# Compressed branch and block gates run between the units of q, k and v

**Profile.** One profiled execution on the slowest core, in us unless ns is written; L12 is line 12 of the kernel. 1 busy time (PEld: TensorE's weight loads), 2 busy tenths in 40 slices (PEclk: granted clock), 3 DMA queues, 4 the chain that ended last, 5 costly groups with the idle time before them and its releaser, 6 DMA issues.

```text
span 2923.1 us, 33800 instructions
## 1 busy us (share of the span) xinstructions
PE 2858.3 (98%) x13586; PEld 2282.5 (78%) x13586; DVE 1254.6 (43%) x2039; ACT 1156.1 (40%) x1817; POOL 1110.9 (38%) x506
## 2 busy tenths in 40 slices
PE   8999989899999999999999999999999899999999
PEld 6888867777777887888887777888887567888887
DVE  4333244354555246333334435433337555533323
ACT  4232233355654453322224544332235455332323
POOL 3444433022224524444432213444443333444443
PEclk9999999899999999999999999999999999999999
DMA  4443232122212312222321112223322242222322
GB/s 146 152 137 125 93 111 87 51 82 78 83 65 101 114 61 93 95 100 97 109 83 58 58 51 80 94 101 105 107 86 87 81 129 94 94 101 95 118 91 80
DMA packets 83364, 275.55 MB, mean 94 GB/s; under 512 B 14183, under 2 KB 20583, under 8 KB 82568
## 3 DMA queue, kind: packets, MB, share of 16 engines
q1 hardware_dynamic: 73292, 257.10, 25.7%
q0 software_dynamic: 9440, 15.16, 1.5%
q10 hardware_dynamic: 476, 1.12, 0.1%
HBM read 271.13 MB, written 10.58 MB: 96 GB/s over the span
## 4 chain that ended last, share of the span: by engine, by line
PE 89%; DVE 6%; ACT 3%; issue 1%; DMA 1%; SPq 0%; POOL 0%; DVEq 0%; ACTq 0%
PE bank L442 20%; PE bank L443 20%; PE bank L444 20%; PE bank L597 5%; PE bank L601 5%; PE bank L599 5%; PE bank L624 1%; PE bank L829 1%; PE bank L663 1%; PE bank L651 1%; DVE tmp L1620 1%; PE bank L798 1%; PE bank L968 1%; DMA raw<-in_w 1%; PE bank L859 1%
## 5 line engine op out<-in xcount | busy, mean ns | idle before, releaser
L2178 POOL TENSOR_TENSOR w_lo<-raw,w_hi 128x1024 fp32r<-128x1024 f32 (+1 forms) x423 | 1073.5, 2541 | 1656.6 <-ACT w_hi L1119 1656.6
L1119 ACT ACTIVATE w_hi<-raw 128x1024 fp32r<-128x1024 f32 (+1 forms) x424 | 469.5, 1108 | 1267.2 <-PE bank L444 1133.8
L442 PE MATMUL bank<-a_hi,w_hi 128*128 128x512 f32 x1760 | 696.4, 396 | 19.5 <-DVE a_lo L1602 7.2
L444 PE MATMUL bank<-a_lo,w_hi 128*128 128x512 f32 x1760 | 686.9, 390 | 0.0
L443 PE MATMUL bank<-a_hi,w_lo 128*128 128x512 f32 x1760 | 686.9, 390 | 0.0
L442 PEld LDWEIGHTS bank<-a_hi,w_hi 128*128 128x128 f32 x1760 | 331.7, 188 | 101.1 <-issue 12.2
L443 PEld LDWEIGHTS bank<-a_hi,w_lo 128*128 128x128 f32 x1760 | 331.6, 188 | 71.9 <-issue 4.5
L444 PEld LDWEIGHTS bank<-a_lo,w_hi 128*128 128x128 f32 x1760 | 331.6, 188 | 69.2
L597 PE MATMUL bank<-a_hi,w_hi 128*128 128x512 f32 x704 | 284.7, 404 | 1.9 <-issue 0.8
L601 PE MATMUL bank<-a_lo,w_hi 128*128 128x512 f32 x704 | 282.2, 401 | 0.0
L599 PE MATMUL bank<-a_hi,w_lo 128*128 128x512 f32 x704 | 277.2, 394 | 0.0
(11 more groups left out here) (314 smaller groups left out, 3475.1 us busy)
## 6 DMA issues: line engine op xcount, KB each, us to landing
raw<-in_w SPq DMA_DIRECT2D x360, 512.0 KB, 3.4
raw<-in_w SPq DMA_DIRECT2D x64, 704.0 KB, 4.0
bias_rows<-bias_table POOLq DMA_DIRECT2D x4, 2048.0 KB, 29.4
strip<-bias_rows SPq DMA_DIRECT2D x16, 448.0 KB, 4.2
cw<-in_cw POOLq DMA_DIRECT2D x4, 1024.0 KB, 5.5
terms<-forget_cumsum SPq DMA_DIRECT2D x8, 512.0 KB, 8.0
terms<-forget_cumsum SPq DMA_DIRECT2D x8, 384.0 KB, 6.7
x<-in_x_t SPq DMA_DIRECT2D x4, 512.0 KB, 7.6
```

The costliest lines, as they stand in the source:

```text
L442: mm(dst, high[:, w], hi[:, kbase + b], start=start and b == 0, stop=False)
L444: last = mm(dst, high[:, w], lo[:, kbase + b], start=False, stop=stop and b == nk - 1)
L1119: act(w_hi[v % 3][:, 0:nk * P], raw[v % 5][:, 0:nk * P], ACT.Copy).then_inc(sem("w_hi_ready"), 1)
L2178: eng.tensor_tensor(w_lo[v % 5][:, 0:nk * P], raw[v % 5][:, 0:nk * P], w_hi[v % 3][:, 0:nk * P].bitcast(F32), ALU.subtract).then_inc(sem(" ...
```

**Timings so far.**

| what | value |
|---|---|
| median of three runs | 2926.3 us |
| profiled execution: its own time, and its span | 2924.95 us, 2923.1 us |
| TensorE busy | 2858.3 us (98%) |
| TensorE weight loads | 2282.5 us (78%) |
| VectorE busy | 1254.6 us (43%) |
| ScalarE busy | 1156.1 us (40%) |
| GpSimd busy | 1110.9 us (38%) |
| chain that ended last | TensorE 89%, VectorE 6%, ScalarE 3% |

**Reference program.**

```python
def compress(kv, pe, w1, w2):        # (B,S,G,hd) -> (B,Nc,G,hd), 31 blocks of 32 positions, stride 16
    ...
    blocks = blocks + pe[None, None, :, None, :]
    ...
    return jax.nn.silu(flat @ w1) @ w2
...
q, kv, nsa_g, conv_in, q_mem, merge_g = jnp.split(h @ w_in, split_points, axis=-1)
q = rmsnorm(q.reshape(b, s, N_HEADS, HEAD_DIM), q_norm_g)
kc, vc, ks, vs, kw, vw = [t.reshape(b, s, N_KV_GROUPS, HEAD_DIM) for t in jnp.split(kv, 6, axis=-1)]
k_cmp = rmsnorm(compress(kc, cmp_pe_k, cmp_w1_k, cmp_w2_k), k_norm_g)
v_cmp = compress(vc, cmp_pe_v, cmp_w1_v, cmp_w2_v)
gates = jax.nn.sigmoid(nsa_g.astype(jnp.float32)).astype(x.dtype).reshape(b, s, N_HEADS, 3)
o_nsa = nsa_attention(q, k_cmp, v_cmp, rmsnorm(ks, k_norm_g), vs, rmsnorm(kw, k_norm_g), vw,
                      gates, rel_bias)
```

**Change tried.** The order of the 20 units changes: the four compressed tiles come first, then two selected keys, one q tile, two window keys, two selected values, the other q tiles, and the window values; the weight blocks are stored in that order. Between these units TensorE runs the hidden layers of the compressed branch, its second layers, and the gates. The gates are computed with the 48 gate columns as stationary operand and 512 positions moving, and after the sigmoid they are turned by four transposes. The positions are added by two operations per branch in place of 16. The last turned value tile moves into the first step of the attention.

```diff
+        gates_t = raw_t[0][0:48, :]
...
         tiles = {
-            "qkv0": [("norm", q_t[:, c, :], negq[:, 0:1], "mean_head", 1) for c in range(8)]
-            + [("cc", cc, 0, 0), ("cc", cc, 0, 1), ("cc", cc, 1, 0), ("cc", cc, 1, 1)]
+            "qkv0": [("cc", cc, 0, 0), ("cc", cc, 0, 1), ("cc", cc, 1, 0), ("cc", cc, 1, 1)]
             + [("norm", kk[:, c, :], vcol("kn"), "mean_head", 1) for c in range(2)]
+            + [("norm", q_t[:, 0, :], negq[:, 0:1], "mean_head", 1)]
+            + [("norm", kk[:, 2 + c, :], vcol("kn"), "mean_head", 1) for c in range(2)]
             + [("v", vtok[:, 0], c) for c in range(2)]
-            + [("norm", kk[:, 2 + c, :], vcol("kn"), "mean_head", 1) for c in range(2)]
+            + [("norm", q_t[:, c, :], negq[:, 0:1], "mean_head", 1) for c in range(1, 8)]
             + [("v", vtok[:, 1], c) for c in range(2)],
...
+        block_norms = [t for t, tile in enumerate(tiles["qkv0"]) if tile[0] == "norm"]
+        block_turns = [bank[6], bank[7], bank[7], bank[5]]
...
+            def block_qkv():
+                u, tk = U0["qkv0"], taken0["qkv0"]
+                def project_tile(t):
+                    eng.wait_ge(sem("tile_taken"), tk + t - 3)
+                    unit(u + t, 0, bank[t % 4][:, :], a_hi, a_lo, K8,
+                         parts=split_base["mix_norm"] if t == 0 else None).then_inc(sem("unit_done"), 1)
...
+                def hidden(kv):
                     eng.wait_ge(sem("xc_ready"), kv + 1)
+                    if kv == 1:
+                        eng.wait_ge(sem("kcmp_done"), 2)
                     for half in range(2):
                         eng.wait_ge(sem(f"cw1_in{half}"), 16 * kv + 16)
                         for ht in range(2):
...
                             for j in range(8):
...
+                                last = mm(bank[6 + ht][:, 0:4 * NCMP], cw1[half][:, j, ht * P:(ht + 1) * P],
+                                          xc[:, 8 * half + j], start=half == 0 and j == 0, stop=half == 1 and j == 7)
                         last.then_inc(sem("cw1_used"), 1)
...
+                def key_raw():
+                    eng.wait_ge(sem("chid_ready"), 2)
+                    eng.wait_ge(sem("cw2_in"), 16)
+                    for par in range(2):
+                        for ht in range(2):
+                            last = mm(bank[6][64 * par:64 * par + 64, 0:2 * NCMP], cw2[:, 0, ht, :],
+                                      chid[:, ht, par::2, :], start=ht == 0, stop=ht == 1)
+                    last.then_inc(sem("kcmp_raw"), 1)
...
+                def value_raw():
+                    eng.wait_ge(sem("chid_ready"), 4)
+                    for g in range(4):
+                        for ht in range(2):
+                            last = mm(bank[6 + g % 2][32 * (g % 2):32 * (g % 2) + NCMP, g // 2 * HD:(g // 2 + 1) * HD],
+                                      chid[:, ht, g, :], cw2[:, 1, ht, :], start=ht == 0, stop=ht == 1)
+                    last.then_inc(sem("vcmp_raw"), 1)
+                def gate_raw():
+                    eng.wait_ge(sem("wg_split"), 1)
+                    eng.wait_ge(sem("vcmp_done"), 2)
+                    for b in range(NCH):
+                        w = slice(b * 48, (b + 1) * 48)
+                        mm(bank[7][0:48, :], wg_hi[:, w], a_hi[:, b], start=b == 0, stop=False)
+                        mm(bank[7][0:48, :], wg_lo[:, w], a_hi[:, b], start=False, stop=False)
+                        last = mm(bank[7][0:48, :], wg_hi[:, w], a_lo[:, b], start=False, stop=b == NCH - 1)
+                    last.then_inc(sem("gates_raw"), 1)
+                def gate_turn():
+                    eng.wait_ge(sem("gates_opened"), 1)
+                    for tt in range(NTT):
+                        last = eng.transpose(bank[6][:, tt * 48:(tt + 1) * 48], gates_t[:, tt * P:(tt + 1) * P],
+                                             ident[0:48, 0:48])
+                    last.then_inc(sem("gates_turned"), 1)
+                for t in range(4):
+                    project_tile(t)
+                hidden(0)
+                project_tile(4)
+                key_raw()
+                project_tile(5)
+                head_mean(0)
+                key_mean()
+                project_tile(6)
+                head_mean(1)
+                hidden(1)
+                project_tile(7)
+                head_mean(2)
+                value_raw()
+                project_tile(8)
+                head_mean(3)
+                gate_raw()
+                project_tile(9)
+                head_mean(4)
+                gate_turn()
+                project_tile(10)
+                eng.wait_ge(sem("gates_ready"), 1)
+                block_turn_v(0)
+                project_tile(11)
+                block_turn_v(1)
+                for t in range(12, 19):
+                    project_tile(t)
+                    head_mean(t - 7)
+                project_tile(19)
+                block_turn_v(2)
+            def block_turn_v(v):
+                eng.wait_ge(sem("tile_taken"), taken0["qkv0"] + (10, 11, 19, 20)[v])
+                if v == 2:
+                    eng.wait_ge(sem("vtok_done"), 2)
+                for j in range(NTT):
+                    last = eng.transpose(block_turns[v][:, j * P:(j + 1) * P], vt[v % 2][:, j * P:(j + 1) * P], ident)
+                last.then_inc(sem("v_turned"), 1)
...
-                eng.wait_ge(sem("kcmp_done"), 2)
-                eng.wait_ge(sem("vcmp_done"), 2)
+                eng.wait_ge(sem("tile_taken"), taken0["qkv0"] + 18)
                 cmp_scores(0)
                 for c in range(NCH):
                     for br in range(2):
                         first, second = conv_unit(4 * c + 2 * br), conv_unit(4 * c + 2 * br + 1)
                         advance(first, 6)
+                        if c == 0 and br == 0:
+                            block_turn_v(3)
...
-            project("qkv0", a_hi, a_lo, parts=split_base["mix_norm"])
-            small(v0["qmem"], wg_hi, wg_lo, 48, "wg_split", "gates_raw")
-            compress()
+            block_qkv()
...
+            def block_qkv():
+                u, tk = U0["qkv0"], taken0["qkv0"]
...
+                def gate_sigmoid():
+                    eng.wait_ge(sem("gates_raw"), 1)
+                    act(gates_t, bank[7][0:48, :], ACT.Sigmoid).then_inc(sem("gates_opened"), 1)
+                    log_exp_tables()
+                def gate_copy():
+                    eng.wait_ge(sem("gates_turned"), 1)
+                    act(gates[:, :, :], bank[6][:, 0:NTT * 48].rearrange("p (t n) -> p t n", n=48), ACT.Copy)\
+                        .then_inc(sem("gates_ready"), 1)
...
+                log_exp_tables()
+                for t in range(4):
+                    ahead("qkv0", 0, t, 4)
+                hidden(0)
+                ahead("qkv0", 0, 4, 4)
+                square(0)
+                eng.wait_ge(sem("wg_in"), 16)
+                act(wg_hi[:, :], wg_raw[:, :], ACT.Copy).then_inc(sem("wg_hi_done"), 1)
+                key_square()
+                ahead("qkv0", 0, 5, 4)
+                square(1)
+                head_root(0)
+                key_root()
+                ahead("qkv0", 0, 6, 4)
+                square(2)
+                head_root(1)
+                hidden(1)
+                ahead("qkv0", 0, 7, 4)
+                square(3)
+                head_root(2)
+                value_copy()
+                ahead("qkv0", 0, 8, 4)
+                square(4)
+                head_root(3)
+                gate_sigmoid()
+                ahead("qkv0", 0, 9, 4)
+                head_root(4)
+                gate_copy()
+                ahead("qkv0", 0, 10, 4)
+                turned_v(0)
+                ahead("qkv0", 0, 11, 4)
+                square(5)
+                turned_v(1)
+                for t in range(12, 18):
+                    ahead("qkv0", 0, t, 4)
+                    square(t - 6)
+                    head_root(t - 7)
+                ahead("qkv0", 0, 18, 4)
+                head_root(11)
+                ahead("qkv0", 0, 19, 4)
+                turned_v(2)
+                turned_v(3)
...
+            def block_qkv():
+                u, tk = U0["qkv0"], taken0["qkv0"]
+                def compressed_in(t):
+                    _, dst, kv, pair = tiles["qkv0"][t]
+                    wait("unit_done", u + t + 1)
+                    for par in range(2):
+                        r = slice(64 * par, 64 * par + 64)
+                        eng.tensor_copy(dst[0:64, kv, 2 * pair + par, :], bank[t][r, :])
+                        last = eng.tensor_copy(dst[64:P, kv, 2 * pair + par, 0:S - 1], bank[t][r, 1:S])
+                    last.then_inc(sem("tile_taken"), 1)
+                def places(kv):
+                    wait("tile_taken", tk + 2 * kv + 2)
+                    if kv:
+                        wait("cw1_used", 2)
+                    at = VEC["pek" if kv == 0 else "pev"]
```

(168 more changed lines are left out.)

**Outcome.** Faster: a run takes 0.71% less time than it did.

The changed kernel takes 2906.54 us, the median of four runs (2904.21 to 2907.56), against 2927.24 us of the kernel before in four runs beside it. The ratio is 0.9929, with a 95% interval of 0.9915 to 0.9944. That is 20.7 us less by the medians. The profiled executions differ by 18.0 us (2924.95 and 2906.99 us), which lies inside the interval. The forecast was 2909.3 us, 17.0 us less than the 2926.3 us known then.

What follows compares the result with a forecast made beforehand. TensorE was taken to bound the stage, with a serial chain of 48.8 us after its last unit. Work of 26.5 us, changes of 1.6 and about 4 uncovered make 32, 17 less: 2909.3 us, range 2904.0 to 2914.5.

Steps and rivals of the forecast that it cites:

- what the stage holds besides its units: From the last unit's product to the first compressed score: TensorE work and uncovered waits, 32 us instead of 48.8.
- Gates of 20 us become 24 products of 0.23 us, 5.5 us: Gates on TensorE: 19.9 us at a granted clock of 0.52 become 24 products of 512 columns, 5.5 us.
- Waits of some 10 us hide behind units: Waits for weight split, value positions, small roots and table loads, about 10.5 us with other rest, mostly hide behind 5.5 us units.
- the new wait in front of the second hidden layer: TensorE waits for VectorE's in-order queue with only one unit as cover; about 4 us are not covered.
- Turns, small products and changes: On TensorE: four turns of about 0.1 us, small products and last turned v about 2 us, product changes 1.6 us.
- The hidden layers keep 18.1 to 18.4 us: The compressed branch's two hidden layers on TensorE, 9.37 and 9.05 us before, keep their 18.1 to 18.4 us together.
- The slower side: Interleaved narrow products halve the clock; five following units take 11 instead of 5.5 us, costing 27 us, ending at 2936; slower 0.02.

**Why the prediction was right.**

The main cause of the measured 20.7 us (2927.24 to 2906.54 us) is the form of the gates. With the form alone changed, the gates still behind all 20 units, the kernel took 2909.15 us, 15.6 us less than the 2924.76 us of the kernel before beside it. In the traces the stage, counted from the sum of squares ahead of it to the first compressed score, became 13.5 us shorter, against 18.4 us for the whole change. The order between the units is worth less: with all of the change but the form of the gates, the kernel took 2915.91 us, 8.9 us less than the 2924.76 us, and the stage became 7.3 us shorter. The two overlap, so the order adds only about 5 us (18.4 - 13.5) to the form.

For what the stage holds besides its units, 32 us were forecast (the forecast's own terms add up to 31.7). The trace has 30.4.

- Gates of 20 us become 24 products of 0.23 us, 5.5 us: this was right. They took 5.7 us at a granted clock of 1.00. The reason is twofold. There are 24 products in place of 96, and they ran at the 2.4 GHz level, where the 96 before were granted 0.52. With the 48-column form put back between the units the clock fell from 1.00 to 0.50 within the gates, with no wait ahead of them. There 29 of the products took 3.30 us while the clock was at 1.00. At that pace 96 would take about 10.9 us, an estimate by which some 9 of the 14.3 us saved are the clock and some 5 the number of products.
- Waits of some 10 us hide behind units: this was right in kind, and the new wait in front of the second hidden layer was foreseen at its place and by its cause, VectorE's queue. It was forecast at about 4 us and measured 5.1. Two pieces of that queue were longer than thought: an addition of 992 columns took 1.8 us instead of 1.3, and the split of the gate weights 2.67 us, where the kernel before had 1.41, with a subtraction on GpSimd running at the same time. Turns, small products and changes, put at 4.0 us, took 2.8. That all of this came to 7.9 us, where 8.0 were forecast, is luck: the two misses offset each other.
- The hidden layers keep 18.1 to 18.4 us: this step failed. The forecast kept times that held only at the clock of before. There the first began at half clock behind the narrow gates and took 9.37 us, and the second was granted 0.82 after a wait. After the change the first ran at the full clock in 7.14 us; the second began at half clock behind the new wait and took 9.63. The sum was 16.8 us, a gain of 1.6 us that the forecast did not have. So the stage became 18.4 us shorter where 17 were forecast. That lies inside the interval of the measured 20.7 us (16.4 to 24.9), so no further cause is needed for the difference.
- The slower side, the clock pulled to half for five units by narrow work between them, did not come: the units next to the gates ran at 1.00. The forecast named narrow products for it, and no 48-column ones were left. It is a real effect, though. With 48-column gates between the units, the first 4.0 us of the next unit ran at 0.50.

What the change left: with the value positions added before VectorE's first norm, and the gate weights split after the compressed key, the kernel took 2897.64 us, ratio 0.9907 to the kernel before (0.9891 to 0.9924), where the change itself has 0.9929. The idle time of 5.1 us was gone and both hidden layers took 7.14 us. In the traces the first compressed score came 7.6 us earlier than in the changed kernel. So the interleaving had given back some 7.6 us of what it could win: 5.1 us as the new wait and 2.5 us as the slow start behind it.

**What to carry to other kernels.**

A long row of products with few moving columns is worth turning around, even at the price of some transposes: here it cost TensorE's clock too, for itself and for what followed. When side work is moved between units, list the queue of every helper engine between two products in order. What the next product needs goes first, and what it doesn't need goes behind, since an idle time on TensorE can be paid twice, here as 5.1 us of waiting and as 2.5 us of half clock after it.

**What the runs showed of the hardware.**

The clock fell without idle time in the profile. In the kernel with 48-column gates between the units, TensorE is shown as busy for 4.00 of 4.00 us while the granted clock went down (0.86 on average), and for 4.00 of 4.00 us behind that at 0.50, the 1.2 GHz level. The Trainium skill, "TensorE: Matmul & The Clock Gate", Part 1, says that the clock is set by how busy the engine has been recently, with the low level for an idle engine. The slow start after the wait of 5.14 us agrees with that; the fall here came in a stretch that the profile counts as busy throughout, and for such a row of narrow products the measurement decides.

VectorE's split of the gate weights and a subtraction on GpSimd, each with two inputs from SBUF, both took longer side by side in the changed kernel. The split (128x384) took 2.67 us and the subtraction 3.74 us. Without the other they took 0.56 us (the split, in the kernel with VectorE's order mended) and 2.40 us:

```profile
446.07 0.56 DVE L1872 TENSOR_TENSOR wg_lo<-wg_raw,wg_hi 128x384 fp32r<-128x384 f32 x1
```

GpSimd's next subtraction there began at 447.49, after the end of this one, and took 2.37 us. Not everything was slowed. The slow subtraction ran from 447.44 to 451.18, at first beside VectorE's addition of positions, which ended at 449.02. Both additions together took 3.61 us there, and 3.68 us in the kernel with the mended order, where no subtraction ran beside them. The subtraction then ended 2.2 us after the addition, and the split 0.4 us after the subtraction, as if each had waited for the one ahead of it. No run tests this by itself. The Trainium skill, "GPSIMD Engine Reference", section "Specifications", says that GpSimd shares its SBUF interfaces with VectorE and that they contend where a VectorE instruction has two SBUF inputs. The split and the subtraction agree with that; the additions, with two inputs from SBUF as well, show that the VectorE side need not be the slower one.
